# An encoder with a top-2-of-8 expert layer: FP32R combine, fewer fillers, other VectorE orders, a last turn split by halves, one slot table

### Which function is being tuned?

```python
def moe_swiglu(h, router, w_gate, w_up, w_down):        # F = 3584, E = 8
    logits = einsum('btd,de->bte', h, router)
    top_v, top_i = top_k(logits, 2)
    gates = sum(one_hot(top_i, 8) * softmax(top_v)[..., None], axis=-2)
    for e in range(8):
        out += gates[..., e:e + 1] * swiglu(h, w_gate[e], w_up[e], w_down[e])

h = concatenate([meta_tokens, x], axis=1)               # 272 x 1024
h = h + pool_mixer(rms_norm(h, pool_norm), pool_w, pool_scale)
h = h + swiglu(rms_norm(h, dense_norm), dense_w_gate, dense_w_up, dense_w_down)
h = h + conv_mixer(rms_norm(h, conv_norm), conv_w_in, conv_kernel, conv_w_out)
h = h + moe_swiglu(rms_norm(h, moe_norm), moe_router, moe_w_gate, moe_w_up, moe_w_down)
out = rms_norm(h, final_norm)[:, 16:]
```

### What does the change do?

1. The combine of the last pass: `y_rows` is split into `y_hi` and `y_lo`, `pickT` is FP32R, and each output tile gets two FP32R products in place of one fp32 product. The first 128 tokens still take the old sum on VectorE; for the second 128 the old sum is put into PSUM by an fp32 product with the identity, and the final RMSNorm reads PSUM, its square sum taken by halves. The order of the output tiles is new, and the last of the four stores is issued by ScalarE.
2. The last pass's `pick` is made in every pass as `pick_now`, in place of once behind the loop. Its turned copy to SBUF moves from ScalarE to VectorE.
3. The hidden tile of the last step of each pass is turned into two PSUM banks, and `mT_hi`, `mT_lo` and the wait of the down product go by halves. TensorE there waits for `slots_copied` as well, since bank 3 also holds the slots.
4. `info` holds token number, one and gate for each expert, so that a slot call has two fp32 products in place of four.
5. Fillers at the start: 5, then 3 behind the first turns, in place of 14.
6. VectorE orders: in the dense layer's start `lo(4)` moves behind all `residual_lo`, which move one group back; two comparisons of the routing over both token tiles at once; `gathered(0)` ahead of `slots_out(0)`.

```diff
@@ dense layer's start, VectorE
             for g in range(GROUPS):
 ...
-                if g < 2:
-                    lo(3 + g)
-                residual_lo(1, 2 * g)
-                residual_lo(1, 2 * g + 1)
+                if g == 0:
+                    lo(3)
+                else:
+                    residual_lo(1, 2 * g - 2)
+                    residual_lo(1, 2 * g - 1)
+            residual_lo(1, KD - 2)
+            residual_lo(1, KD - 1)
+            lo(4)
             lo(5)
@@ start, TensorE
-            fill_wait(7, 14)
+            fill_wait(7, 5)
             pe.wait_ge(tok_in[2], 16)
             for c in range(KD):
                 last = nc.tensor.transpose(ps[:, 4, c * R:(c + 1) * R], tok[0:R, 2, c * P:(c + 1) * P], ident[0:R, 0:R])
             last.then_inc(tok_turned, 1)
+            fill_wait(7, 3)
@@ routing, VectorE
-            for tt in range(TT):
-                nc.vector.tensor_scalar(oh1[:, tt, :], iota[:, 0:E], ixf[:, tt, 0:1], None, ALU.is_equal)
-                link(nc.vector.tensor_scalar(oh2[:, tt, :], iota[:, 0:E], ixf[:, tt, 1:2], None, ALU.is_equal))
+            numbers = iota[:, 0:E].rearrange("p (a e) -> p a e", a=1).to_broadcast([P, TT, E])
+            nc.vector.tensor_tensor(oh1[:, :, :], numbers, ixf[:, :, 0:1].to_broadcast([P, TT, E]), ALU.is_equal)
+            link(nc.vector.tensor_tensor(oh2[:, :, :], numbers, ixf[:, :, 1:2].to_broadcast([P, TT, E]), ALU.is_equal))
 ...
+            gathered(0)
             nc.vector.memset(next_slots[:, :], 0.0).then_inc(slots_cleared, 1)
             dve.wait_ge(slots_cleared, 1)
             slots_out(0)
-            gathered(0)
@@ slots, TensorE
                 for tt in range(TT):
-                    mm(ps[0:CAP, 3, 0:2], pick[:, tt, :], token_id[:, tt, :], start=(tt == 0), stop=(tt == TT - 1))
-                for tt in range(TT):
-                    last = mm(ps[0:CAP, 3, 2:3], pick[:, tt, :], gates[:, tt, bass.ds(t % E, 1)],
+                    last = mm(ps[0:CAP, 3, 0:3], pick[:, tt, :], info[:, tt, bass.ds(t % E, 1), :],
                               start=(tt == 0), stop=(tt == TT - 1))
@@ turn and down product, TensorE
+        def hidden_in(s):
+            return ((2, slice(0, 4)),) if s < STEPS - 1 else ((2, slice(0, 2)), (3, slice(2, 4)))
 ...
                 def turn_hidden(s):
                     pe.wait_ge(mul_done, 1 + STEPS * t + s + 1)
+                    if s == STEPS - 1:
+                        pe.wait_ge(slots_copied, t + 2)
                     for k in range(4):
-                        last = nc.tensor.transpose(ps[:, 2, k * CAP:(k + 1) * CAP], hid_m[0:CAP, k * P:(k + 1) * P], ident[0:CAP, 0:CAP])
+                        bank, at_ = (2, k) if s < STEPS - 1 else (2 + k // 2, k % 2)
+                        last = nc.tensor.transpose(ps[:, bank, at_ * CAP:(at_ + 1) * CAP], hid_m[0:CAP, k * P:(k + 1) * P],
+                                                   ident[0:CAP, 0:CAP])
+                        if s == STEPS - 1 and k == 1:
+                            last.then_inc(hid_turned, 1)
                     last.then_inc(hid_turned, 1)
 ...
-                    pe.wait_ge(mT_lo_done, STEPS * t + s + 1)
                     for k in range(4):
+                        if k == 0 or (s == STEPS - 1 and k == 2):
+                            pe.wait_ge(mT_lo_done, TURNED * t + s + 1 + k // 2)
@@ in the pass, VectorE
+                    if r == 17:
+                        make_pick(t, pick_now).then_inc(pick_held, 1)
@@ behind the passes, ScalarE
+            for h in range(2):
+                act.wait_ge(y_done, 2 * n_pass + h + 1)
+                nc.scalar.activation(y_hi[0:CAP, 512 * h:512 * h + 512], y_rows[0:CAP, 512 * h:512 * h + 512],
+                                     ACT.Copy).then_inc(y_hi_done, 1)
 ...
@@ behind the passes, VectorE
-            make_pick(n_pass - 1).then_inc(last_pick, 1)
+            dve.wait_ge(pickT_turned, 1)
+            nc.vector.tensor_copy(pickT[0:CAP, :, :], ps[0:CAP, 3, 0:TT * P].rearrange("p (a t) -> p a t", a=TT)).then_inc(pickT_done, 1)
+            for h in range(2):
+                at_ = slice(512 * h, 512 * h + 512)
+                dve.wait_ge(y_hi_done, h + 1)
+                nc.vector.tensor_tensor(y_lo[0:CAP, at_], y_rows[0:CAP, at_], y_hi[0:CAP, at_].bitcast(F32),
+                                        ALU.subtract).then_inc(y_lo_done, 1)
 ...
@@ behind the passes, TensorE
-            pe.wait_ge(last_pick, 1)
+            pe.wait_ge(pick_held, n_pass)
             for tt in range(TT):
-                last = nc.tensor.transpose(ps[0:CAP, 3, tt * P:(tt + 1) * P], pick[:, tt, :], ident[:, :])
-            last.then_inc(pickT_ready, 1)
+                last = nc.tensor.transpose(ps[0:CAP, 3, tt * P:(tt + 1) * P], pick_now[:, tt, :], ident[:, :])
+            last.then_inc(pickT_turned, 1)
+            pe.wait_ge(sum_in, 16)
+            for h in range(2):
+                mm(ps[:, h, :], ident[:, :], racc[:, 1, 512 * h:512 * h + 512], start=True, stop=False)
             pe.wait_ge(pickT_done, 1)
             pe.wait_ge(xg_lo_done, TT * n_pass + TT)
-            for tt in range(TT):
-                for h in range(2):
-                    pe.wait_ge(y_done, 2 * n_pass + h + 1)
-                    mm(ps[:, (6, 0)[tt] + h, :], pickT[0:CAP, tt, :], y_rows[0:CAP, 512 * h:512 * h + 512],
-                       start=True, stop=True).then_inc(comb_ready, 1)
+            for h in range(2):
+                pe.wait_ge(y_lo_done, h + 1)
+                for tt in (1, 0):
+                    o = ps[:, (6, 0)[tt] + h, :]
+                    mm(o, pickT[0:CAP, tt, :], y_hi[0:CAP, 512 * h:512 * h + 512], start=tt == 0, stop=False)
+                    mm(o, pickT[0:CAP, tt, :], y_lo[0:CAP, 512 * h:512 * h + 512], start=False, stop=True).then_inc(comb_ready, 1)
```

More of the change, by code:

```diff
@@ L132, in build_encoder @@
         pick = place("pick", A_AH + 18432, [P, TT, CAP], F32)
-        pickT = place("pickT", A_AH + 19456, [P, TT, P], F32)
+        pickT = place("pickT", A_AH + 19456, [P, TT, P], F32R)
+        pick_now = place("pick_now", A_AL + 18432, [P, TT, CAP], F32)
+        y_hi = place("y_hi", A_AH, [P, D], F32R)
+        y_lo = place("y_lo", A_AL, [P, D], F32R)
         xg32 = place("xg32", A_NH, [P, KD, SEQ], F32)
@@ L156, in build_encoder @@
         mask = place("mask", region(64), [P, TT, E], F32)
-        gates = place("gates", region(64), [P, TT, E], F32)
+        info = place("info", region(3 * 64), [P, TT, E, 3], F32)
         slot_of = place("slot_of", region(8 * (ROUNDS * E + 4)), [P, TT, ROUNDS * E + 4], F32)
@@ L164, in build_encoder @@
         over = place("over", region(32), [P, ROUNDS - 1], F32)
-        token_id = place("token_id", region(32), [P, TT, 2], F32)
         next_slots = place("next_slots", region(32), [P, 3], F32)
@@ L174, in build_encoder @@
                                                  small[:, 4:6], small[:, 6:7], small[:, 8:11], small[:, 12:14])
+        half_sum, half_bias = small[:, 14:16], small[:, 7:8]
         hn_dram = nc.dram_tensor("hn_dram", (SEQ, D), F32).ap()
@@ L180, in build_encoder @@
         TURNS = ((0, 0), (1, 0), (0, 1), (1, 1))
+        LAST_TURNS = ((1, 0), (1, 1), (0, 0), (0, 1))
         G_BANK = (6, 0)
@@ L264, in build_encoder @@
         mT_lo_done = sem("mT_lo_done")
-        pickT_ready = sem("pickT_ready")
         pickT_done = sem("pickT_done")
@@ L278, in build_encoder @@
         slots_held = sem("slots_held")
-        last_pick = sem("last_pick")
+        pick_held = sem("pick_held")
+        pickT_turned = sem("pickT_turned")
+        y_hi_done = sem("y_hi_done")
+        y_lo_done = sem("y_lo_done")
+        bias_done = sem("bias_done")
         sum_in = sem("sum_in")
@@ L321, in turn_after @@
             return 12 * s + 11 if s < STEPS - 1 else PASS_S - 5
+        TURNED = STEPS + 1
+        def hidden_in(s):
+            return ((2, slice(0, 4)),) if s < STEPS - 1 else ((2, slice(0, 2)), (3, slice(2, 4)))
         block = ctx.enter_context(nc.Block())
@@ L437, in _ @@
                 sp.sem_inc(raw_full[expert_slot[j]], 16)
-            for i in range(2 * TT):
-                tt, h = divmod(i, 2)
+            for i, (tt, h) in enumerate(LAST_TURNS[:3]):
                 sp.wait_ge(out_ready, i + 1)
@@ L507, in _ @@
             pool.memset(pick[:, :, :], 0.0).then_inc(pick_zero, 1)
+            pool.memset(pick_now[:, :, :], 0.0).then_inc(pick_zero, 1)
             pool.memset(y_rows[:, :], 0.0).then_inc(arena_zero, 1)
@@ L511, in _ @@
             for tt in range(TT):
-                pool.iota(token_id[:, tt, 0:1], pattern=[[0, 1]], base=P * tt, channel_multiplier=1,
+                pool.iota(info[:, tt, :, 0], pattern=[[0, E]], base=P * tt, channel_multiplier=1,
                           allow_small_or_imprecise_dtypes=True).then_inc(ids_done, 1)
-            pool.memset(token_id[:, :, 1:2], 1.0).then_inc(ids_done, 1)
+            pool.memset(info[:, :, :, 1], 1.0).then_inc(ids_done, 1)
```

(69 more changed lines are left out.)

### Where does the old version spend its time?

One profiled execution on the slowest core, in us unless ns is written; L12 is line 12 of the kernel. 1 busy time (PEld: TensorE's weight loads), 2 busy tenths in 40 slices (PEclk: granted clock), 3 DMA queues, 4 the chain that ended last, 5 costly groups with the idle time before them and its releaser, 6 DMA issues.

```text
span 1372.7 us, 21739 instructions
## 1 busy us (share of the span) xinstructions
PE 1351.1 (98%) x7471; PEld 1058.6 (77%) x7471; DVE 1091.9 (80%) x1164; ACT 923.2 (67%) x1064; POOL 108.4 (8%) x123
## 2 busy tenths in 40 slices
PE   8999999999999999999999999999999999999997
PEld 7999999999977767776776777677677767767774
DVE  6766665487578889888888988888898888889886
ACT  6544444343477778777777877777787777778775
POOL 4000000000022001002000100200020020002000
PEclk9999999999999999999999999999999999999998
DMA  9555564645499999999999999999999999999980
GB/s 309 189 182 183 183 217 157 211 154 185 154 368 341 378 374 361 374 370 382 363 370 376 366 370 371 372 366 370 374 369 366 374 369 365 373 375 376 359 330 31
DMA packets 207928, 427.42 MB, mean 311 GB/s; under 512 B 7876, under 2 KB 54020, under 8 KB 207892
## 3 DMA queue, kind: packets, MB, share of 16 engines
q1 hardware_dynamic: 205268, 417.49, 83.8%
q0 software_dynamic: 2480, 8.91, 2.4%
q10 hardware_dynamic: 144, 0.52, 0.1%
HBM read 420.09 MB, written 6.82 MB: 311 GB/s over the span
## 4 chain that ended last, share of the span: by engine, by line
PE 96%; DVE 2%; ACT 1%; issue 0%; DVEq 0%; POOL 0%; POOLq 0%
PE ps L1316 23%; PE ps L1317 23%; PE ps L1318 23%; PE ps L1078 8%; PE ps L1080 8%; PE ps L1079 8%; PE ps L1350 1%; PE ps L1394 1%; PE ps L1094 0%; DVE w_lo L775 0%; DVE n_lo L782 0%; DVE mT_lo L1040 0%; ACT mT_hi L739 0%; PE ps L1289 0%; PE ps L1227 0%
## 5 line engine op out<-in xcount | busy, mean ns | idle before, releaser
L775 DVE TENSOR_TENSOR w_lo<-raw,w_hi 128x1024 fp32r<-128x1024 f32 x792 | 917.8, 1217 | 67.1 <-ACT w_hi L571 65.8
L571 ACT ACTIVATE w_hi<-raw 128x1024 fp32r<-128x1024 f32 x792 | 795.5, 1055 | 127.3 <-PE ps L1318 88.8
L1316 PE MATMUL ps<-w_hi,xg_hi 128*96 128x512 f32 x896 | 356.1, 397 | 1.4 <-DVE xg_lo L1008 1.4
L1318 PE MATMUL ps<-w_hi,xg_lo 128*96 128x512 f32 x896 | 353.3, 394 | 0.0
L1317 PE MATMUL ps<-w_lo,xg_hi 128*96 128x512 f32 x896 | 353.2, 394 | 0.0
L1318 PEld LDWEIGHTS ps<-w_hi,xg_lo 128*96 128x96 f32 x896 | 144.8, 162 | 62.9 <-issue 0.3
L1316 PEld LDWEIGHTS ps<-w_hi,xg_hi 128*96 128x96 f32 x896 | 145.2, 162 | 60.6 <-issue 1.5
L1317 PEld LDWEIGHTS ps<-w_lo,xg_hi 128*96 128x96 f32 x896 | 145.2, 162 | 59.5 <-issue 0.5
L1078 PE MATMUL ps<-n_hi,w_hi 128*128 128x258 f32 x640 | 182.9, 286 | 1.8 <-DVE n_lo L782 1.8
L1316 PE MATMUL ps<-w_hi,mT_hi 128*96 128x512 f32 x448 | 177.1, 395 | 4.7 <-DVE mT_lo L1040 4.7
L1079 PE MATMUL ps<-n_lo,w_hi 128*128 128x258 f32 x640 | 181.4, 283 | 0.0
(11 more groups left out here) (199 smaller groups left out, 992.5 us busy)
## 6 DMA issues: line engine op xcount, KB each, us to landing
raw<-moe_w_gate SPq DMA_DIRECT2D x112, 1024.0 KB, 6.7
raw<-moe_w_up SPq DMA_DIRECT2D x112, 1024.0 KB, 7.4
raw<-moe_w_down SPq DMA_DIRECT2D x112, 1024.0 KB, 7.6
raw<-dense_w_gate SPq DMA_DIRECT2D x14, 1024.0 KB, 5.0
raw<-dense_w_up SPq DMA_DIRECT2D x14, 1024.0 KB, 5.1
raw<-dense_w_down SPq DMA_DIRECT2D x14, 1024.0 KB, 5.0
raw<-conv_w_in SPq DMA_DIRECT2D x12, 1024.0 KB, 5.2
raw<-conv_w_out SPq DMA_DIRECT2D x4, 1024.0 KB, 5.8
```

The lines of the kernel that those rows point to most:

```text
L571: nc.scalar.activation(w_hi[:, q % RING, :], raw_sub(q), ACT.Copy).then_inc(hi_done, 1)
L775: nc.vector.tensor_tensor(w_lo[:, q % RING, :], raw_sub(q), w_hi[:, q % RING, :].bitcast(F32), ALU.subtract).then_inc(lo_done, 1)
L1316: mm(o, tok_hi, wh, start=first, stop=False)
L1318: return mm(o, tok_lo, wh, start=False, stop=last_one)
```

### How fast was the old version?

| | |
|---|---|
| time, median of 3 runs | 1373.41 us (1370.91 to 1375.01) |
| profiled execution: its own time | 1374.39 us |
| profiled execution: span | 1372.7 us |
| PE busy | 1351.1 us (98%) |
| DVE busy | 1091.9 us (80%) |
| ACT busy | 923.2 us (67%) |
| chain that ended last | PE 96%, DVE 2%, ACT 1% |
| HBM traffic | 427.42 MB, 311 GB/s over the span |
| granted TensorE clock, 1359.3 to 1366.3 us | 0.53 |
| granted TensorE clock, 385.9 to 388.0 us | 0.58 |
| start to start of two FP32R products of 512 columns in a pass | 0.23 us |

### What happened to the run time?

New time over old: 0.9867, so faster.

| | before | after |
|---|---|---|
| median | 1373.94 us (1370.91 to 1375.01, 4 runs) | 1355.22 us (1355.10 to 1355.36, 4 runs) |
| span of the profiled execution | 1372.7 us | 1353.4 us |
| its mean granted clock | 0.994 | 0.998 |

The ratio is 0.9867, with a 95% interval of 0.985 to 0.9884: 18.7 us less. The profiled executions differ by 19.3 us. Executions of the kernel before differ among themselves by more than 4 us, with their mean granted clock; those of the changed kernel agree within 0.3 us.

What follows compares the result with a forecast made beforehand. TensorE was taken to set the end, with 96% of the chain of waits on it. Savings of 5.0 + 4.5 + 2.5 + 2.5 + 1.3 = 15.8 us gave 1357.6 us, range 1352 to 1363.

Steps and rivals of the forecast that it cites:

- The end, 5 us forecast: Serial end: early `pick_now`, identity products and eight FP32R products (1.8 us) for a 6.90 us fp32 combine; about 5 us saved.
- about 3 us were forecast: At the end, the split into `y_hi` and `y_lo` becomes serial; first `y_lo` about 3 us behind the last product.
- Each pass, 4.5 and 2.5 us forecast: Expert passes: halves remove most of 4.7 us waits for `mT_lo`, 4.5 us; one table halves slot products, 2.5 us.
- VectorE did not come late for `w_lo`: Slower case, in each pass: second `mT` half and `pick_now` delay VectorE, 2 us a pass, 1375 us; slower given 0.01.
- The start, 2.5 us forecast: Start: fewer fillers and new VectorE order against `n_lo` waits, together 3.6 us, less 1.1 us for the clock: 2.5 us.
- The 1.1 us: Start: 1.1 us deducted for a granted clock that may fall in the longer idle.
- Routing, 1.3 us forecast: Routing: two fewer linked steps, and `gathered(0)` ahead of `slots_out(0)` against the 1.4 us wait for `xg_lo`; 1.3 us saved.
- a risk of the new kernel alone: Slower case: fewer fillers and new gaps keep the clock at half level longer at start, routing and end; slower given 0.01.

### Why was the prediction right in the time, and where a step was wrong?

The forecast was 1357.6 us, 15.8 us less than before; 1355.2 us were measured. The main cause is work and waits taken off TensorE, which was busy for 98% of the span, and off the serial end behind it. Between the two traces that is 2.6 us by the slot table, 4.2 us by the halves of the last turn, 3.2 us at the start, 4.9 us at the end, and 1.1 us by VectorE's orders at routing, 16.0 us in sum. The rest, 3.2 us, is granted clock around routing, lost in the traced execution of the kernel before and in many others of it, and in none that was timed of the changed one. At the end too the larger part, 3.2 of the 4.9 us, is clock. So about a third of the 19.3 us between the traces is clock that the kernel before was losing.

**The end, 5 us forecast: right in size, but the size was set against the wrong price.** The forecast set 6.9 us of fp32 products against 1.8 us of FP32R products, and named the granted clock near 0.5 without saying what of the 6.9 us it made. The end got 4.9 us shorter. But with the combine put back to fp32 alone the kernel took 1356.37 us, 1.15 us more: the same fp32 products took 3.70 us at a granted clock of 1.00. Before, TensorE had idled 2.2 us for `pick` and 0.7 us for `pickT`, and the combine ran at 0.53; in four traced kernels with the old end it took 6.7 to 7.1 us each time. The early `pick_now` takes the 2.2 us away and the identity products fill the gap ahead of the combine. That one of them, or both, kept the clock is argued from these traces: no run has one without the other. The wait for `y_lo`, 1.2 us, did not bring the clock down again. The combine began 3.55 us behind the start of the last expert product, where about 3 us were forecast. The Trainium skill (FP8 and Floating Point Precision, TensorE Precision Notes) says that true FP32 takes four passes through the array. The trace agrees: 0.93 us for an fp32 product of 512 columns at full clock (3.70 us for four) is four times the 0.23 us of an FP32R one.

**Each pass, 4.5 and 2.5 us forecast: right.** TensorE's wait of 0.6 us for `mT_lo` left all eight passes. With the tile turned whole again the kernel took 1359.03 us, 3.8 us more, and the wait of 4.7 us in total was back. Not all of the wait is won, since TensorE's next product starts 0.1 us behind the last turn in any case. The slot table, one product per token tile in place of two, gave 0.33 us in each pass, 121.05 to 120.72 us in the kernel before with the slot table and the routing orders changed, which lie ahead of the passes. That is 2.6 us in eight passes, for 2.5 forecast over nine calls. The ninth call, ahead of the passes, shows no gain of its own: there TensorE goes on to wait for `xg_lo`. VectorE did not come late for `w_lo`: no such wait is in TensorE's list after the change.

**The start, 2.5 us forecast: 3.2 us.** With fewer fillers the first mean product came 0.8 us earlier, near the 0.7 us forecast for them (1.8 less 1.1 for the clock). The 1.1 us stood on no row, and what it was set aside for measured more: the sixteen token turns took 3.62 us in place of 1.97, and cost what the earlier start won. The column of the granted clock reads 1.00 there nevertheless, so that this is the clock is not shown. The stretch from there to the product of the first mean square got 2.4 us shorter (34.81 to 31.67 for that product, less the 0.8 us), more than the fall of the waits for `n_lo` from 1.8 to 0.2 us. Part of the difference is that a wait is counted from the shown end of a product, which lies behind the point where the next would start: from start to start the three stops took 2.2 us more than the pace of 0.12 us, where the waits count 1.8. That the new order on VectorE does all of it is read from the traces, since no run has it alone.

**Routing, 1.3 us forecast: this is the step that missed.** The orders gave about what was forecast: with the old comparisons back the kernel took 0.7 us more, and with the slots copied ahead of the gathered rows on VectorE again 0.46 us more. But the routing stretch and the first pass up to its turned rows got 4.4 us shorter between the two traces (2.8 and 1.9 us, less 0.33 us of the slot table). The difference is the clock. In the kernel before the sixteen gather products took 3.63 us at a granted clock of 0.53, for 1.97 us after, and seven of the first expert products were followed at 0.43 us in place of 0.23, with three more in between: 1.7 and 1.6 us. The forecast took the clock for a risk of the new kernel alone and did not price what the old one was already losing, though its trace showed 0.58 there.

**What of the clock is shown, and what is open.** The loss is not in every execution of the kernel before: of sixteen timed side by side, eight took 1370.9 to 1372.1 us at a mean clock of 0.996 and eight took 1374.4 to 1375.1 us at 0.994. Against the first group the change is worth about 16.0 us, near the 15.8 us of the forecast; none of that group is traced. The changed start alone left the loss (1366.8 to 1371.4 us). With the two comparisons, the gathered rows first and the slot table alone, six of seven executions took 1366.7 to 1368.0 us, and the seventh, which is traced, had its loss at the start and full clock at routing. The fall at the first expert products goes with the dry spells of TensorE ahead of it: with both old VectorE orders put back into the changed kernel all four executions took 1357.7 to 1357.8 us, and the clock was 0.52 from 382.0 to 385.5 us in the traced one; with only the longer wait for `xg_lo`, 1.44 us, one of four had a loss, with only the old comparisons none of eight. In the kernel before with only the comparisons changed, so with the 1.44 us alone, three of ten took about 2.2 us more, at a place that is not traced. The earlier fall, in the gather, was in none of the four traces of the changed kernel with old orders back, though in three of them the products ahead of it were the same as before the change and TensorE idled the same 0.64 us. It was seen in the kernel before and with the start changed alone. What decides it stays open. The Trainium skill (TensorE: Matmul & The Clock Gate, What's actually happening) says that the watch over TensorE's activity is free-running and does not reset when a kernel starts. The spread of one kernel's executions fits that, but no run here set the phase.

### What carries over to other kernels?

Read the granted clock of each short stretch of the kernel as it stands, before pricing a change: a stretch near 0.5 behind an idle spell of TensorE may give back more than the spell itself once the spell is gone. Here 2.2 us of idle stood ahead of a combine that took 6.9 us in place of the 3.7 us of full clock. Price a faster form of product against the old form at full clock as well: here the faster form was worth 1.15 us, and the clock 3.2 us. And compare several executions of a kernel by their mean clock before a difference of 0.2% is given to an instruction.

### What was not expected of the hardware?

- Two idle spells of TensorE of 0.64 and 1.44 us at routing cost clock in four of four executions, in the one traced with 0.52 from 382.0 to 385.5 us; in the same kernel with the first alone there was no loss in eight executions, with the second alone one in four. In the kernel before with the second alone three of ten were slower by about 2.2 us.
- Idle time of 1.2 us ahead of the combine left the clock at 1.00; idle time of 2.2 and 0.7 us with 0.4 us of work between was followed by 0.53.
- In one of seven executions with the start and its fourteen fillers unchanged the clock was lower for the first 60 us (0.84 and 0.91 in the mean), which cost about 6 us.
